# An unread 512-column matmul ahead of each exponent group's mask matmul in a Mamba-2 forward scan

**Profiler page.** One profiled execution on the slowest core, in us unless ns is written; L12 is line 12 of the kernel. 1 busy time (PEld: TensorE's weight loads), 2 busy tenths in 40 slices (PEclk: granted clock), 3 DMA queues, 4 the chain that ended last, 5 costly groups with the idle time before them and its releaser, 6 DMA issues.

```text
span 1334.3 us, 18151 instructions; the slowest of 8 cores (1323.8 to 1334.3 us)
## 1 busy us (share of the span) xinstructions
PE 1097.3 (82%) x5972; PEld 544.2 (41%) x5972; DVE 452.4 (34%) x808; ACT 397.4 (30%) x791; POOL 265.8 (20%) x298
## 2 busy tenths in 40 slices
PE   1389999989984489999908766999999879999991
PEld 1244554444453345555403332444443334444340
DVE  3243223222315866665605651221201331221105
ACT  3252222211134545555516662111101221111103
POOL 5021000011004556556510001111111101120110
PEclk8599999999986555555559887999999879999996
DMA  9867344346510000000062315746544746554543
GB/s 206 137 127 112 71 80 48 41 70 80 66 44 25 1 1 1 1 1 1 1 111 79 92 51 66 93 64 87 72 64 62 143 95 88 71 69 68 78 56 126
DMA packets 101583, 91.70 MB, mean 69 GB/s; under 512 B 20632, under 2 KB 90904, under 8 KB 101368
## 3 DMA queue, kind: packets, MB, share of 16 engines
q0 software_dynamic: 90240, 55.63, 33.2%
q1 hardware_dynamic: 11256, 34.93, 8.3%
HBM read 137.39 MB, written 8.78 MB: 110 GB/s over the span
## 4 chain that ended last, share of the span: by engine, by line
PE 68%; DMA 10%; DVE 8%; ACT 6%; issue 5%; POOL 1%; DVEq 0%; ACTq 0%; SPq 0%; POOLq 0%
PE ps L1025 11%; PE ps L1018 11%; PE ps L1044 11%; PE ps L719 8%; PE ps L743 5%; DMA arena<-w_in 4%; DMA arena<-w_ada 4%; PE ps L705 3%; PE ps L892 3%; PE ps L984 3%; PE ps L891 3%; PE ps L917 2%; DMA arena<-w_out 2%; DVE arena L1455 1%; DVE arena L1462 1%
## 5 line engine op out<-in xcount | busy, mean ns | idle before, releaser
L1018 PE MATMUL ps<-arena 128*128 128x512 bf16 x704 | 171.4, 387 | 27.4 <-DMA arena<-w_gate 12.2
L1025 PE MATMUL ps<-arena 128*128 128x512 bf16 x704 | 168.2, 382 | 0.4 <-DMA arena<-w_up 0.4
L1044 PE MATMUL ps<-arena 128*128 128x512 bf16 x704 | 159.5, 386 | 6.7 <-DVE arena L1584 5.7
L719 PE MATMUL ps<-arena 128*128 128x512 bf16 (+3 forms) x664 | 145.0, 365 | 10.6 <-DMA arena<-w_in 7.1
L1578 DVE TENSOR_TENSOR arena<-arena,ps 128x512 bf16<-128x512 bf16 x88 | 60.5, 688 | 254.0 <-PE ps L1025 253.5
L1258 ACT ACTIVATE arena<-ps 128x512 bf16<-128x512 f32 x88 | 52.4, 597 | 243.7 <-PE ps L1018 243.7
L1018 PEld LDWEIGHTS ps<-arena 128*128 128x128 bf16 x704 | 69.6, 99 | 113.8 <-issue 33.8
L1044 PEld LDWEIGHTS ps<-arena 128*128 128x128 bf16 x704 | 69.7, 99 | 96.2 <-issue 18.2
L1025 PEld LDWEIGHTS ps<-arena 128*128 128x128 bf16 x704 | 69.4, 99 | 86.1 <-issue 4.8
L743 PE MATMUL ps<-arena 128*128 128x512 bf16 x392 | 97.2, 387 | 6.0 <-DVE arena L1376 6.0
L1102 ACT ACTIVATE arena<-ps,arena 128x512 bf16<-128x512 f32 (+1 forms) x70 | 45.1, 645 | 175.7 <-PE ps L743 138.5
(11 more groups left out here) (173 smaller groups left out, 1388.8 us busy)
## 6 DMA issues: line engine op xcount, KB each, us to landing
arena<-x SPq DMA_DIRECT2D x32, 512.0 KB, 4.7
arena<-w_ada POOLq DMA_DIRECT2D x12, 1024.0 KB, 12.0
arena<-w_gate POOLq DMA_DIRECT2D x22, 512.0 KB, 5.8
arena<-w_up POOLq DMA_DIRECT2D x22, 512.0 KB, 7.6
arena<-w_down POOLq DMA_DIRECT2D x44, 256.0 KB, 4.0
out<-arena SPq DMA_DIRECT2D x16, 512.0 KB, 2.6
arena<-w_in POOLq DMA_DIRECT2D x16, 256.0 KB, 10.7
arena<-dftc SPq DMA_DIRECT2D x8, 256.0 KB, 4.9
```

The source lines that it names most:

```text
L719: ins = pe.matmul(PB(pa)[0:wc, 0:ntok], lhsT=w[:, k, 0:wc], rhs=rhs, start=(k == 0), stop=(k == 7))
L1018: ins = pe.matmul(PB(gb), lhsT=wgs[n % 2][:, k, fi * 128:(fi + 1) * 128], rhs=h2T[:, k, tok0:tok0 + 512], start=(k == 0), stop=(k == 7))
L1025: ins = pe.matmul(PB(ub), lhsT=wus[n % 2][:, k, fi * 128:(fi + 1) * 128], rhs=h2T[:, k, tok0:tok0 + 512], start=(k == 0), stop=(k == 7))
L1044: ins = pe.matmul(PB(t), lhsT=hT[:, fc, t * 128:(t + 1) * 128], rhs=wds[n % 4][:, fc % 2, :], start=(fc == 0), stop=(fc == NFC - 1))
```

**Old kernel.**

| | us |
|---|---|
| median of 3 runs | 1335.49 |
| the profiled execution's own time | 1335.87 |
| its span, slowest core | 1334.3 |
| TensorE matmul busy | 1097.3 (82%) |
| VectorE busy | 452.4 (34%) |
| ScalarE busy | 397.4 (30%) |
| GpSimd busy | 265.8 (20%) |
| mask matmuls (L891), 128 of them, busy | 64.5 |
| matmuls over 22 rows (L892), 128 of them, busy | 63.5 |

**Reference program.**

```python
seg = a_cs[:, :, :, None] - a_cs[:, :, None]
lower = jnp.tril(jnp.ones((CHUNK, CHUNK), dtype=bool))[:, :, None, None]
decay = jnp.exp(jnp.where(lower, seg, -jnp.inf))
scores = jnp.einsum('bcqgn,bcsgn->bcqsg', Cq, Bq)
y_diag = jnp.einsum('bcqsg,bcqsgr,bcsgrp->bcqgrp', scores, decay, xq)
y_off = jnp.einsum('bcqgn,bcgrpn,bcqgr->bcqgrp', Cq, h_in, jnp.exp(a_cs))
```

**Change tried.** In `pe_expo`, a matmul of the identity with 512 columns of `B_tok` is written to the exponent bank ahead of the mask's matmul, for each of 16 chunks, 4 groups and 2 directions: 128 in all. The mask's matmul has `start=True` and overwrites what the new one left in its columns; nothing reads the result.

```diff
@@ -887,6 +887,8 @@
                 if cc > 2 or g > 0:
                     pc, pg = (cc, g - 1) if g > 0 else (cc - 1, 3)
                     pe.wait_ge(*eex.at(pc, pg, d))
+
+                pe.matmul(PB(EX[d]), lhsT=ident, rhs=B_tok[:, cc, :], start=True, stop=True)
                 o = PB(EX[d])[:, 0:384].rearrange("p (j q) -> p j q", j=3)
                 pe.matmul(o, lhsT=ident, rhs=maskF3 if d == 0 else maskB3, start=True, stop=False)
                 pe.matmul(o, lhsT=L_all[b:b + 22, 4 * d + g, s, :], rhs=R_all[b:b + 22, :, s, :], start=False,
```

**Predicted.** The prediction took TensorE at clock 0.50 to bound the forward scan: 128 added matmuls at 0.43 us add 55 us, with no wait removed, giving 1390 us. The range, 1285 to 1400 us, also covers a lifted clock at about 1295 us.

**Outcome.** Run time went down by 1.1%.

The changed kernel takes 1318.53 us (median of 4 runs) beside 1335.43 us before: a ratio of 0.9885, with a 95% interval of 0.9858 to 0.9911. It is faster, by about 15 us. The ratio compares fast runs alone, since one of the 4 runs before was slow at 1380.41 us. The profiled execution took 1319.01 us, its span is 1317.5 us.

What follows compares the result with a forecast made beforehand.

Steps and rivals of the forecast that it cites:

- That TensorE sets the pace of the scan at the low clock: Forward scan at clock 0.50: TensorE, busy 29.13 of 30 us, sets the pace, so added work is paid in full.
- The price of a new matmul at the low clock: Forward scan at 0.50: each 512-column matmul costs 0.43 us, 128 of them 55 us, bounds 52 and 73 us.
- the choice of the likeliest case: Forward scan: clock stays at 0.50, giving 1390 us; slower by over 2% had chance 0.54.
- One row: Output projection: 512-column matmuls lift the clock within some 5 us; it stays at 1.00 with TensorE busy 14.19 of 20 us.
- The other case, a lifted clock: Forward scan: clock rises to 1.00, TensorE's work halves, about 1295 us; faster by over 2% had chance 0.38.
- The cold start: Start of the forward scan, before the clock rises: the lifted case put its cost at nothing.
- The bound at the high clock: Forward scan at 1.00: VectorE, busy 19.79 of 30 us, becomes the bound; the stage falls from 193 to some 150 us.

**Why the prediction was wrong.**

**The main cause of the outcome is the clock.** The dense matmul lifts TensorE from 1.2 to 2.4 GHz in the forward scan and keeps it there: the granted clock goes from 0.50 to 1.00 at about 494 us on the slowest core, and a chunk from 12.26 to 11.02 us. The same 128 matmuls over 64 rows, with the same columns, places and waits, left the clock at 0.50, and the kernel took 1402.04 us. With the matmul in the first four of 16 chunks alone the clock fell back to 0.50 some 6 us after the last one, and the kernel was as fast as before (ratio 1.0014, 0.9994 to 1.0034).

**That TensorE sets the pace of the scan at the low clock** was right: 29.13 of 30 us busy before, and with the matmul over 64 rows all of its cost, 69.8 us, was paid.

**The price of a new matmul at the low clock**, 0.43 us, was right: 0.43 us in the first chunk after the change, from 466.97 to 467.40 us.

**The step that failed is the choice of the likeliest case.** The prediction said that the clock would stay at 0.50, and so 1390 us, since a TensorE busy for 97% had never been lifted in the scan and 4096 more columns beside 12,000 "do not change that picture by much". The clock rose on all eight cores. The busy share didn't tell which way it would go: in these runs TensorE stood at 0.50 while busy for 97% (before) and 100% (64 rows), and at 1.00 while busy for 80% (after). The Trainium skill, "TensorE: Matmul & The Clock Gate", section "What's actually happening", says that "the default state is throttled, and activity releases the throttle". The trace agrees in that TensorE works at 0.50 through the whole scan before and at 1.00 once the new matmuls have lifted it; but work that the profile counts as busy, 30.00 of 30 us with the matmul over 64 rows, left it at 0.50.

One row was also read too far. That the clock, once lifted in the output projection, "then stays at 1.00" is so for 740 to 760 us, but not for the stretch just ahead: from 734 to 738 us it was back at 0.50, and TensorE had no matmul from 732 to 736 us.

**The other case, a lifted clock, was named, but its time, 1295 us, was too low by 23 us.** The gain of 1.15% lies within 2% of the kernel before, to which the prediction gave a chance of 0.08. It took the stage to fall from 193 to some 150 us with VectorE as the bound. VectorE's 19.79 of 30 us alone would make 127 us; what fills the rest was not said. Two terms were mis-sized:

- *The cold start*, put at nothing. The clock doesn't rise with the first new matmul. On the slowest core TensorE worked at 0.50 until about 494 us, some 27 us after it: the first two steps from chunk to chunk took 29.0 us instead of 25.1 us before, 3.9 us lost. On core 4, lifted between 464 and 468 us, they took 21.7 us, so the late rise costs about 7.4 us. Seven of the eight cores rose late, so the slowest core, which is the metric, was one of them.
- *The bound at the high clock.* By 150 of 193 us a chunk would fall to 9.5 us, an estimate; it fell to 11.02 us, which over 13 chunks makes 19 us. The 13 chunks gain 13 x (12.26 - 11.02) = 16.1 us. With the matmul over 64 rows a chunk took 16.56 us, all of it TensorE's work; half of that is 8.3 us, an estimate of TensorE's work at the full clock, and 24.09 of 30 us busy gives 8.9 us of the 11.02. VectorE, the bound that the prediction took, is busy for 20.33 of 30 us. So no engine is full: the rest is waiting in a ring, in which VectorE's sum lets TensorE go on to its next product and the exponent group behind it, ScalarE takes the exponential, and VectorE multiplies. That several paths of the ring are about equally long is argued from three runs: cutting 1.34 us from VectorE's products shortened a chunk by 0.66 us, adding 1.8 us of matmul lengthened it by 0.86 us, and cutting 1.33 us from GpSimd's gate changed nothing.

The 16.1 us gained and the 3.9 us lost make 12.2 us of the 16.8 us between the two profiled spans. Of the rest, 2.25 us lie ahead of the first chunk's add and 2.4 us behind the last one's. In the kernel before, the first add lies between 471.6 and 477.8 us on the eight cores, so 2.25 us is no more than cores differ by; no run tells whether either part belongs to the change. How much of the new matmuls' own time is paid at the full clock stays open too: adding them a second time was paid by about half, and taking them away lets the clock fall. What in the matmul over 128 rows lifts the clock, where the one over 64 rows doesn't, stays open as well.

**What to carry to other kernels.**

Read the granted clock next to the busy share in every stage: a TensorE that is 97% busy at 0.50 is no proof that work can only be added at a loss, and work that nobody reads may pay for itself if it lifts the clock. When a profile can't say whether the clock will move, work out both cases, and price the lifted one by the waits between engines and not by the next busiest engine alone; the chain of waits names one path, and shortening it shows whether another of the same length lies beside it. Look at all cores: when the clock rises differs between them, and so does when the stage starts. A comparison of spans mixes the two; the time of the stage itself on each core keeps them apart.

**What the runs showed of the hardware.**

- In the kernel before, TensorE ran the whole forward scan at 0.50, on every core, while busy for 96 to 97% of the time from 500 to 650 us.
- The clock rose at different times on the cores of one program: between 464 and 468 us on core 4, between 488 and 492 us on four cores, and at about 494 us on three. From each core's own first new matmul that is about 27 us on six cores, 22 us on one and under 3 us on core 4 (estimates from the mean clock of short stretches). Why core 4 was earlier stays open.
- With the new matmul twice in each place, the clock was up between 468 and 472 us on the slowest core, at most 9 us after the first one.
- The same matmul with 512 columns over 64 rows instead of 128 left the clock at 0.50 through the scan on all eight cores, and took 0.54 us instead of 0.43 us from its start to that of the next.
- With the new matmul gone after four chunks, the slowest core's clock stayed at 1.00 until between 520 and 522 us, 5 to 7 us after the last one. TensorE had been idle for about half of the 2 us ahead, from 518 to 520 us. By 528 us all eight cores were at 0.50 again.
